# Pairing the low score passes of a differential attention on 64-row halves, and asking for gate and key weights one block later

## The edit

In layer 0, for all tiles but the streams' (tile 8), the first passes of both maps are now issued together, and the second passes follow later, each with only the 64 rows that are not zero: map 0 on rows 0 to 63, map 1 on rows 64 to 127, alternating, each with its own bank of PSUM. Both maps are announced as done with the last pair. On cores 2 and 3 the loads of the gate weights (16 of 256 KB) and of the key weights (2 of 512 KB) are no longer issued at the end of the output projection but in the query block, behind the load of the rotation table.

```diff
-    def load(self, sp, dram, raw):
+    def load_queries(self, sp, dram):
 
         col = KVL + ROPE
         for k in range(KC):
...
         sp.dma_start(self.gcq, dram["norm_cq"]).then_inc(self.uq_loaded, 16)
         for k in range(3):
             sp.dma_start(self.uq[:, k, :], dram["w_uq"][k * P:(k + 1) * P, :]).then_inc(self.uq_loaded, 16)
+
+    def load_gates(self, sp, dram, raw):
+
+        col = KVL + ROPE
         for u in range(2):
             c0 = QL + 512 * u
             for k in range(KC):
...
                     sp.wait_ge(y_done, 2 * N)
-                    plain.load(sp, dram, raw)
+                    plain.load_queries(sp, dram)
                 store_latents(N - 1)
...
+            def high_scores(m):
+
+                t = tile_of(m)
+                pe.wait_ge(qk_lo, m + 1)
+                pe.wait_ge(q_doubled, m + 1)
+                if m == 0:
+                    pe.wait_ge(masks_ready, 1)
+                wait(pe, exp_done, 2 * m)
+                for mp in range(2):
+                    for bank, k0, n in role.score_chunks(t, 2 * mp):
+                        pe.matmul(sc[:, bank, 0:n], qh[:, mp, :], km[:, mp, k0:k0 + n], start=True, stop=False)
+
+            def low_scores(m):
+
+                pairs = list(zip(role.score_chunks(tile_of(m), 0), role.score_chunks(tile_of(m), 2)))
+                for i, pair in enumerate(pairs):
+                    for mp, (bank, k0, n) in enumerate(pair):
+                        own = halves[mp][0]
+                        last = pe.matmul(sc[:, bank, 0:n], ql[own, mp, :], km[own, mp, k0:k0 + n], start=False, stop=True)
+                        if i == len(pairs) - 1:
+                            last.then_inc(s_done, 1)
...
                 if old:
                     turn_a(c - 2, 0)
-                if mid:
+                if mid and tile_of(c - 1) != SAMPLE:
+                    high_scores(c - 1)
+                elif mid:
                     scores(c - 1, 0)
                 if old and tile_of(c - 2) != SAMPLE:
                     turn_a(c - 2, 1)
                 if proj and cut < KC:
                     project(c, range(cut, KC))
                 if mid and tile_of(c - 1) != SAMPLE:
-                    scores(c - 1, 1)
+                    low_scores(c - 1)
...
             for j, t in enumerate(role.own):
                 sp.dma_start(cs[:, j, :], dram["cs"][:, t * 96:(t + 1) * 96]).then_inc(cs_loaded, 16)
+            plain.load_gates(sp, dram, begin.raw)
             sp.dma_start(uv[:], dram["w_uv"].rearrange("(k p) n -> p k n", p=P)).then_inc(uv_loaded, 16)
```

## The program it belongs to

```python
def _diff_core(q, k, v, lam, q_pos, k_pos):
    s = jnp.einsum('bqhd,bkhd->bhqk', q, k, preferred_element_type=jnp.float32) * (A_HEAD_DIM ** -0.5)
    p = _masked_softmax(s, q_pos, k_pos).reshape(b, A_HEADS, 2, sq, -1)
    a = p[:, :, 0] - lam * p[:, :, 1]
    return jnp.einsum('bhqk,bkhe->bqhe', a.astype(v.dtype), v)
...
            h = _rmsnorm(x, norm_b[j])
            cq, g = jnp.split(h @ w_in_b[j], [Q_LORA], axis=-1)
            q = (_rmsnorm(cq, norm_cq[j]) @ w_uq[j]).reshape(b, s, B_HEADS, B_NOPE + B_ROPE)
...
            o = o.reshape(b, s, B_WIDTH) * jax.nn.silu(g)
            x = x + o @ w_out_b[j]
```

## The kernel as it stood

| | us |
|---|---|
| time, median of 3 runs | 783.26 (781.82 to 786.0) |
| time of the profiled execution | 783.55 |
| span of core 2, the slowest | 780.4 |
| spans of cores 0 and 1 | 634.2, 668.2 |
| span of core 3 | 776.4 |
| spans of cores 4, 5, 6, 7 | 776.1, 773.4, 775.2, 772.6 |
| TensorE busy on core 2 | 705.4 (90%) |
| wait of core 2 for the start of the query block (at 547.0) | 15.7 |
| wait of core 3 for the same (at 636.9) | 10.5 |

### Profiler output for the unedited kernel

How to read it: one execution, slowest core, us unless ns; L and a number is a source line. 1 busy time by engine, 2 the same in 40 slices (tenths; PEclk the granted TensorE clock), 3 DMA queues, 4 the chain that set the end, 5 groups by cost and what they waited for, 6 DMA issues and landing times. The chain is left out here.

```text
span 780.4 us, 11011 instructions; the slowest of 8 cores (634.2 to 780.4 us)
## 1 busy us (share of the span) xinstructions
PE 705.4 (90%) x3538; PEld 571.8 (73%) x3538; DVE 404.3 (52%) x1005; ACT 372.1 (48%) x1072; POOL 204.1 (26%) x422
## 2 busy tenths in 40 slices
PE   3699999999999999999998699982899989999894
PEld 3578888788888878888777588872545578888773
DVE  3588687776867768677675443340112233322221
ACT  4676666666666765657565332220212244443410
POOL 0354444444444444444441111110210100000000
PEclk9899999999999999999998899996899999999997
DMA  7822121121211212111142731109500021111021
GB/s 204 263 86 79 49 71 55 38 74 49 73 53 42 70 48 76 51 56 57 48 117 65 227 109 55 55 35 343 196 1 1 1 54 42 41 41 41 1 81 58
DMA packets 48498, 60.59 MB, mean 78 GB/s; under 512 B 6064, under 2 KB 30512, under 8 KB 48432
## 3 DMA queue, kind: packets, MB, share of 16 engines
q1 hardware_dynamic: 48144, 59.28, 24.7%
q10 hardware_dynamic: 288, 0.52, 0.2%
HBM read 52.12 MB, written 7.67 MB: 77 GB/s over the span
## 5 line engine op out<-in xcount | busy, mean ns | idle before, releaser
L111 PE MATMUL core_a_pj<-core_wide_h,core_a_store 128*128 128x512 f32 x432 | 180.8, 419 | 12.1 <-DVE core_wide_l L1200 12.0
L113 PE MATMUL core_a_pj<-core_wide_h,core_a_store 128*128 128x512 f32 x432 | 172.8, 400 | 0.0
L112 PE MATMUL core_a_pj<-core_wide_l,core_a_store 128*128 128x512 f32 x432 | 172.6, 399 | 0.0
L111 PEld LDWEIGHTS core_a_pj<-core_wide_h,core_a_store 128*128 128x128 f32 x432 | 82.9, 192 | 27.2 <-issue 12.0
L113 PEld LDWEIGHTS core_a_pj<-core_wide_h,core_a_store 128*128 128x128 f32 x432 | 82.7, 191 | 19.6
L1126 ACT ACTIVATE core_a_p<-core_a_sc,core_a_nmax 128x128 f32<-128x128 f32 (+5 forms) x96 | 60.9, 635 | 73.9 <-DVE core_a_nmax L1385 71.5
L112 PEld LDWEIGHTS core_a_pj<-core_wide_l,core_a_store 128*128 128x128 f32 x432 | 83.0, 192 | 15.2
L1492 POOL TENSOR_TENSOR core_a_roped<-core_a_xcos,core_a_xsin 128x128 f32<-128x128 f32 x96 | 69.3, 741 | 42.8 <-DVE core_a_xsin L1434 42.8
L1385 DVE TENSOR_REDUCE core_a_nmax<-core_a_sc 128x1 f32<-128x128 f32 (+5 forms) x96 | 60.0, 625 | 3.3
L1200 DVE SCALAR_TENSOR_TENSOR core_wide_l<-raw,first_gains,core_wide_h 128x512 fp32r<-128x512 f32 x64 | 49.1, 790 | 10.6 <-ACT core_wide_h L976 10.6
L1112 ACT ACTIVATE core_a_aT<-core_a_tr 128x512 f32<-128x512 f32 (+2 forms) x64 | 28.9, 452 | 50.8 <-PE core_a_tr L706 50.7
(11 more groups left out here) (190 smaller groups left out, 1399.4 us busy)
## 6 DMA issues: line engine op xcount, KB each, us to landing
raw<-in_w_in_a SPq DMA_DIRECT2D x62, 256.0 KB, 2.9
raw<-in_w_out_a SPq DMA_DIRECT2D x16, 256.0 KB, 3.3
core_own_w<-in_w_b SPq DMA_DIRECT2D x16, 256.0 KB, 9.8
raw<-in_w_out_b SPq DMA_DIRECT2D x16, 256.0 KB, 2.6
core_oin<-in_x SPq DMA_DIRECT2D x6, 512.0 KB, 7.0
scratch_o<-core_a_og SPq DMA_DIRECT2D x48, 64.0 KB, 1.5
core_oin<-scratch_o SPq DMA_DIRECT2D x6, 512.0 KB, 4.8
core_a_p<-in_x SPq DMA_DIRECT2D x6, 512.0 KB, 4.3
```

What stands on the lines that cost most here:

```text
L111: pe.matmul(out, stat[0], mov[0], start=first, stop=False)
L112: pe.matmul(out, stat[0], mov[1], start=False, stop=False)
L113: return pe.matmul(out, stat[1], mov[0], start=False, stop=last)
```

## A guess before measuring

The slowest core was taken to set the time: cores 2 and 3 fall near 768 us, core 4 gains net 4 (16.8 saved, 12.8 paid) to about 772, plus 3.2 between span and time: 775.5 us, range 768 to 783.

## On the chip

Run time stayed within half a per cent, up by 0.44%.

| | before | after |
|---|---|---|
| time, median, us | 782.82 | 786.3 |
| ratio after to before, 95% interval | | 1.0044 (1.0032 to 1.0055) |
| span of core 2, profiled execution | 780.4 | 771.4 |
| span of core 3 | 776.4 | 774.2 |
| spans of cores 4, 5, 6, 7 | 776.1, 773.4, 775.2, 772.6 | 784.1, 779.9, 783.1, 779.6 |

The kernel became 0.44% slower. The two parts of the change pull in opposite directions: cores 2 and 3 became faster, cores 4 to 7 slower, and these now set the end.

The account below looks back on a forecast made before the run.

Parts of the forecast that it names:

- a gain on core 2 alone can win little: Whole kernel: core 2 ends at 780.4 us, cores 4 and 3 follow at 776.1 and 776.4, so at most some 4 us.
- the moved loads free the end of the block: Layer 0's block end, cores 2 and 3: latent stores no longer wait behind eighteen loads; about 11 and 8 us won.
- the transfers held the queue back: SyncE's queue on core 2: transfers hold back the gate and key loads, delaying the last latent's store from 533.6 to 544.8.
- The later gate weights: Next block, cores 2 and 3: 5 MB asked for at 536 us still arrive in time at about 370 GB/s.
- the halves run side by side: Second score passes: two halves of 64 rows run side by side, saving 16.8 of 33.5 us on core 4.
- The saving in streaming: Core 4's low passes: 73,728 columns take 33.5 us; side-by-side halves save 16.8 us.
- The price of a visit: Changes of array shape around the paired passes: 0.2 us for each of 64 visits, 12.8 us on core 4.
- that price and saving nearly cancel: Paired passes on core 2: 9.8 against 9.6 us, so near zero.
- the later end of map 0 costs nothing: Score maps now end together; eight projection steps, some 5.5 us and more, precede the result's need, so nothing is charged.
- The strongest way to the other side: Paired passes: halves not side by side, 64 shape changes paid, core 4 at 789, time 792 us; chance of slower 0.14.
- The sum: Whole kernel: slowest core, core 4, at 772 plus 3.2 us between span and time gives 775.5 us.
- 3.2 us between span and time: Whole kernel: the amount added to the slowest core's span, core 4 at 772, to reach the time.

## Looking back

### Why the prediction was wrong

The prediction said 775.5 us, faster by about 1%; measured were 786.3 us, slower by 0.44% (ratio 1.0044, 1.0032 to 1.0055). The main cause: on cores 4 to 7, changing the array from 128 rows to 64-row halves and back costs 0.385 us in each of 64 visits (one visit in each of 8 tiles of 8 heads), more than the paired passes save; a head takes 0.65 us longer, 5.2 us in eight. With the second passes back at full height and all else as changed, the ratio was 0.997 and six heads on core 4 took 410.0 us instead of 413.7. In the time, the pairs cost 6.4 us (779.94 us with the moved loads alone, 786.3 with both parts); where the 1.2 us beyond those 5.2 fall is not shown.

- **That a gain on core 2 alone can win little, at most some 4 us: right.** With the moved loads alone the median span of core 2 fell from 777.8 to 767.1 us, and the kernel went from 782.93 to only 779.94 us (ratio 0.9964, 0.994 to 0.9988), since the slowest of cores 4 to 7 was at 777.8 in the median, against 778.5 before. The 4 us were read from one execution, with core 2 at 780.4 and core 4 at 776.1; measured are 3.0 us.
- **That the moved loads free the end of the block: right.** Eighteen loads stood ahead of the last latent's store in SyncE's queue. The forecast was 11 us on core 2 and 8 on core 3; the waits for the query block fell from 15.7 to 3.9 and from 10.5 to 3.8 us, 11.9 and 6.7 less, and with the moved loads alone the median spans fell by 10.7 and 8.0 us. The later gate weights kept nothing waiting. That the transfers held the queue back was only partly right: three loads of 768 KB took 0.48 us each to issue, so issuing alone explains some 8.7 of the 12.4 us, an estimate.
- **That the halves run side by side: right.** The passes of a pair start 3 ns apart. The Trainium skill says so too ("TensorEngine Tiling (Array Packing)", section Key Properties: different tiles can load and multiply in parallel), and the trace agrees by these 3 ns. The saving in streaming, 16.8 us forecast for core 4, fits but was not measured by itself: in one visit two pairs of 320 columns start 0.254 us apart, which is one full-height step of 0.147 us and the 0.107 us that the weights of the first pair add.
- **The price of a visit: the step that failed.** A visit to the 64-row halves, from the last full-height pass back to the value matmuls, was put at 0.2 us, 12.8 us on core 4, so that 4 us were left as a gain. It was read off one step only, the one into a stretch of 32-column groups (0.24 us instead of 0.15), with a guess for the rest. Measured are four excesses: 0.09 us going in, 0.107 for the weights of the first pair, 0.09 going out, 0.10 for the weights of the first value matmuls, 0.385 together. Sixty-four visits at that price are 24.6 us against 16.8 saved, a loss of 7.8; measured over the heads are 5.2. The difference lies at the three shortest tiles. There 1.2 us is waiting that was there before anyway at tile 1 (a step of 0.262 us instead of 0.117 ahead of the value matmuls, in 8 heads). Another 1.6 us is that the second value matmul of tiles 0, 1 and 2 came late before as well, 0.161, 0.184 and 0.185 us after the first one instead of 0.112, so the fourth excess added little there. With one visit more at four tiles, six heads became 7.8 us longer, 0.38 us for a visit where nothing else was waited for. On core 2, with 48 visits, the forecast was that price and saving nearly cancel; its median span was 767.1 us with the moved loads alone and 771.5 with the pairs too.
- **What hides the weight loads was not asked.** The Trainium skill gives the duration of a weight load by its columns and not by its rows ("TensorE: Matmul & The Clock Gate", section LDWEIGHTS): 128 columns over 1.2 are 107 ns, an estimate by that page. The trace agrees: two loads of 64 rows by 128 columns start 0.107 us apart, and the excess in the first pair's step is 0.107. In the kernel before, the first load for the value matmuls starts 0.15 us ahead of its matmul; after a change of shape it starts together with it. The Trainium skill also says that a change of tiling mode drains the engine ("TensorEngine Tiling (Array Packing)", section Key Properties); the 0.09 us on each side fit that.
- **That the later end of map 0 costs nothing: right.** In the new order with full-height passes six heads took 410.0 us, against 409.9 before.
- **The strongest way to the other side named the wrong mechanism.** It expected a loss only if the halves did not run side by side. They did, and it was slower all the same. Its price for a change of shape was the same 0.2 us.
- **The sum has a slip, without weight for the outcome.** Core 4 at 776.1 us less the 4.0 us of gain, plus 3.2 us between span and time, is 775.3 and not 775.5 us. The 3.2 us belong to an execution in which core 2 has the longest span; in the changed kernel, where it is one of cores 4 to 7, 2.1 us lie between. With 778.5 us, the median of the slowest of them, for 776.1, the same sum gives 776.6 us, an estimate.

What a gain would have needed, as an estimate: a visit saves half the columns of its second passes, at 0.455 ns each (0.233 us for 512). To save 0.385 us, 846 columns must be saved, so 1692 streamed by both maps together. Only the two longest tiles, with 2 x 896 and 2 x 1024, have that: the step of the first stayed as long as before, and that of the second is the only one that became shorter (by 0.05 us).

### What to carry to other kernels

Price a visit to another array shape as a whole, from the last matmul of the old shape to the second one after the return: here 0.385 us for each round trip, two changes of shape and two bare weight loads, and the same with one pair inside as with two. By this price, packing would pay where many passes share one visit or the passes are long; no run here had more than two pairs in a visit. Scattered in short groups between full-height matmuls it lost even though the halves ran side by side. And a queue that issues large prefetches should hold what the end of a block waits for ahead of them: 18 loads in front of one small store made core 2 wait 11.9 us longer, yet the kernel sees such a gain only as far as the next slowest core allows. How far that is should be read from several executions: the span of core 4 alone went from 770.1 to 778.9 us with the same kernel.

### What was not expected of the hardware

- A round trip to the 64-row halves costs 0.385 us, of which only 0.18 is entering and leaving; the other half is two weight loads of 0.107 and 0.10 us that nothing hides.
- The first matmul after the return pays although it is the same instruction with the same operands as before (0.214 us to the next one instead of 0.112).
- SyncE took 12.4 us to issue eighteen loads (5 MB), from 532.4 to 544.8 us, and a 128 KB store behind them, ready at 533.6, waited for that. A load of 1.5 KB took 0.43 us to issue and three of 768 KB 0.48 us each, so most of it is issuing itself, whatever the size of a load.
